# Layer-norm sums over partitions through four column groups of TensorE, with one product that adds the groups

**Profiler page.** One profiled execution on the slowest core, in us unless ns is written; L12 is line 12 of the kernel. 1 busy time (PEld: TensorE's weight loads), 2 busy tenths in 40 slices (PEclk: granted clock), 3 DMA queues, 4 the chain that ended last, 5 costly groups with the idle time before them and its releaser, 6 DMA issues.

```text
span 1673.5 us, 15769 instructions
## 1 busy us (share of the span) xinstructions
PE 1556.3 (93%) x5650; PEld 832.7 (50%) x5650; DVE 818.3 (49%) x1715; ACT 417.5 (25%) x973; POOL 221.6 (13%) x266
## 2 busy tenths in 40 slices
PE   5999999999999998999789999979999989599995
PEld 2446455445555555654444544444554654345442
DVE  2332255313986974723644243385947653433225
ACT  4112245314002275531200000052015812100002
POOL 2211000002000003211011011241000411111112
PEclk9999999999999998999889999989999999699998
DMA  7658400212023213402689899931101122399983
GB/s 286 205 178 301 152 1 1 79 52 99 0 101 110 92 51 131 171 1 76 213 290 361 329 367 358 329 144 51 51 0 50 51 101 83 119 347 345 364 294 145
DMA packets 158699, 271.00 MB, mean 162 GB/s; under 512 B 12804, under 2 KB 88212, under 8 KB 158612
## 3 DMA queue, kind: packets, MB, share of 16 engines
q1 hardware_dynamic: 143492, 217.30, 37.3%
q0 software_dynamic: 8064, 29.36, 4.8%
q10 hardware_dynamic: 7056, 23.21, 3.4%
HBM read 245.74 MB, written 24.12 MB: 161 GB/s over the span
## 4 chain that ended last, share of the span: by engine, by line
PE 84%; DVE 8%; ACT 4%; issue 3%; DMA 1%; POOL 0%; DVEq 0%; SPq 0%; ACTq 0%; POOLq 0%
PE psum L887 18%; PE psum L2110 15%; PE psum L372 12%; PE psum L2126 8%; PE psum L1676 7%; PE psum L631 4%; PE psum L288 2%; PE psum L2101 2%; PE psum L1292 2%; PE psum L1649 1%; PE psum L1324 1%; ACT arena L1374 1%; PE psum L299 1%; PE psum L615 1%; PE psum L1312 1%
## 5 line engine op out<-in xcount | busy, mean ns | idle before, releaser
L887 PE MATMUL psum<-arena 128*128 128x512 f32 (+1 forms) x864 | 297.9, 507 | 0.0
L372 PE MATMUL psum<-arena 128*128 128x512 f32 (+1 forms) x608 | 253.3, 574 | 2.3 <-DVE arena L685 1.2
L2110 PE MATMUL psum<-arena 128*128 128x512 f32 x576 | 252.8, 598 | 0.0
L887 PEld LDWEIGHTS psum<-arena 128*128 128x128 f32 x864 | 164.0, 191 | 134.1 <-issue 125.5
L372 PEld LDWEIGHTS psum<-arena 128*128 128x128 f32 x608 | 114.0, 190 | 135.9 <-issue 133.0
L2110 PEld LDWEIGHTS psum<-arena 128*128 128x128 f32 x576 | 110.4, 192 | 137.2 <-issue 137.2
L2126 PE MATMUL psum<-arena 128*128 128x512 f32 x288 | 131.0, 598 | 4.1 <-issue 3.0
L2155 ACT ACTIVATE arena<-psum 128x256 f32<-128x256 f32 x36 | 13.8, 383 | 415.3 <-PE psum L2110 415.3
L1676 PE MATMUL psum<-arena 128*128 128x512 f32 x256 | 111.6, 594 | 2.9 <-DVE arena L1598 2.0
L1076 DVE SCALAR_TENSOR_TENSOR arena<-arena 128x512 f32<-128x512 f32 x120 | 90.2, 752 | 4.3
L2126 PEld LDWEIGHTS psum<-arena 128*128 128x128 f32 x288 | 51.9, 190 | 59.8 <-issue 59.8
(11 more groups left out here) (333 smaller groups left out, 1961.9 us busy)
## 6 DMA issues: line engine op xcount, KB each, us to landing
arena<-in_w_ada SPq DMA_DIRECT2D x24, 2048.0 KB, 8.0
arena<-in_w_gate SPq DMA_DIRECT2D x36, 1024.0 KB, 6.4
arena<-in_w_up SPq DMA_DIRECT2D x36, 1024.0 KB, 10.0
arena<-in_w_down SPq DMA_DIRECT2D x36, 1024.0 KB, 10.6
arena<-in_w_in SPq DMA_DIRECT2D x16, 2048.0 KB, 8.6
expert_out<-arena ACTq DMA_DIRECT2D x32, 512.0 KB, 7.5
arena<-in_w_out SPq DMA_DIRECT2D x6, 2048.0 KB, 7.7
tokens<-arena ACTq DMA_DIRECT2D x10, 512.0 KB, 4.3
```

Of the source, the lines that this page charges most:

```text
L372: i = PE.matmul(ps[:, 0:width], xT[:, k, t * P:(t + 1) * P], w[:, k, cols:cols + width], start=k == 0, stop=k == KC - 1)
L887: i = PE.matmul(ps[:, 0:n], w[:, k, f * P:(f + 1) * P], hT[:, k, ts[0] * P:ts[0] * P + n], start=k == 0, stop=k == KC - 1)
L2110: i = PE.matmul(ps[:], gxT[s % 2][:, k, :], w_gu[s % 3][:, k, :], start=k == 0, stop=k == KC - 1)
```

**Old kernel.**

| what | value |
|---|---|
| time, median of three | 1672.99 us |
| the profiled execution: its time, its span | 1674.8 us, 1673.5 us |
| PE (TensorE) busy | 1556.3 us, 93% |
| DVE (VectorE) busy | 818.3 us, 49% |
| ACT (ScalarE) busy | 417.5 us, 25% |
| chain that ended last, by engine | PE 84%, DVE 8%, ACT 4%, issue 3%, DMA 1% |
| 505 to 590 us (layer 0, projection): PE, DVE, ACT busy | 85.00, 64.36, 21.20 us |
| 620 to 715 us (layer 0, state-space stage): PE, DVE, ACT busy | 87.50, 57.34, 56.00 us |

**Task.**

```python
def layer_norm(x, g, b):
    xf = x.astype(jnp.float32)
    mu = jnp.mean(xf, axis=-1, keepdims=True)
    var = jnp.mean(jnp.square(xf - mu), axis=-1, keepdims=True)
    y = (xf - mu) * lax.rsqrt(var + LN_EPS)
    return (y * g.astype(jnp.float32) + b.astype(jnp.float32)).astype(x.dtype)
```

**Modification.** The ones matrix is cut to 32 columns, and each of the four chunks goes to a column group of its own (32 partitions of the bank each), without accumulation. ScalarE copies the bank to SBUF, times 1/512. One more product adds the groups up: its weights are the first column of `group_sum` repeated 128 times, so that rows 0, 32, 64 and 96 are added and the result stands on all partitions. VectorE reads that total from PSUM: for the mean it subtracts it directly, for the variance it adds the epsilon to it. The totals stand later in TensorE's order: the mean's behind the first `xbc0` feature, the squares' in the middle of the second gate tile, and the context's behind the scan step's first states and ahead of the third step's.

```diff
-        def pe_token_rows(ps, xT, t, w, width, cols=0):
-            for k in range(KC):
+        def pe_token_rows(ps, xT, t, w, width, cols=0, ks=range(KC)):
+            for k in ks:
...
             for f in range(4):
                 pe_features(l, "xbc0", f)
+                if f == 0:
+                    pe_ln_total(l, 0, "ln_sum")
                 pe_ada(l, ada_in2(l), f)
...
-                pe_token_rows(claim("z", l, t), hT, t, slot(in2_slot["z"], 512), 512).then_inc(*fill("z", l, t))
+                ps = claim("z", l, t)
+                pe_token_rows(ps, hT, t, slot(in2_slot["z"], 512), 512, ks=range(4))
+                if n == 1:
+                    pe_ln_total(l, 0, "ln_square")
+                pe_token_rows(ps, hT, t, slot(in2_slot["z"], 512), 512, ks=range(4, KC)).then_inc(*fill("z", l, t))
                 if n == 0:
                     pe_ln_square(l, 0)
...
             act_chunks(l, range(4, 8))
-            act_ln_mean(l, 0)
+            act_ln_part(l, 0, "ln_sum")
...
                 ACT.activation(zs[:, t, :], bank("z", l, t)[:], AF.Silu).then_inc(*drain("z", l, t))
+                if n == 0:
+                    act_ln_part(l, 0, "ln_square")
                 if n == root_at:
                     act_ln_root(l, 0)
...
+        def pe_ln_part(ps, x, w):
+
+            for c in range(4):
+                i = PE.matmul(ps[32 * c:32 * c + 32, 0:w], ones[:, 0:32], x[:, c, :], start=True, stop=True)
+            return i
+
         def pe_ln_sum(l, n):
             x, w = ln_cy(l, n)
             PE.wait_ge(*at("conv", l, n))
-            ps = claim("ln_sum", l, n)
-            for c in range(4):
-                i = PE.matmul(ps[:, 0:w], ones, x[:, c, :], start=c == 0, stop=c == 3)
-            i.then_inc(*fill("ln_sum", l, n))
+            pe_ln_part(claim("ln_sum", l, n), x, w).then_inc(*fill("ln_sum", l, n))
...
+        def act_ln_part(l, n, name):
+            ACT.wait_ge(*at(name, l, n))
+            ACT.activation(mu[n], bank(name, l, n)[:, 0:ln_cy(l, n)[1]], AF.Copy, scale=1.0 / DC).then_inc(*drain(name, l, n))
+
+        def pe_ln_total(l, n, name):
+
             w = ln_cy(l, n)[1]
...
+            ps = claim(name + "_total", l, n)
+            PE.wait_ge(*at(name, l, n, "drained"))
+            PE.matmul(ps[:, 0:w], group_sum[:, 0:1].to_broadcast([P, P]), mu[n], start=True, stop=True).then_inc(*fill(name + "_total", l, n))
...
-            DVE.wait_ge(*at("ln_square", l, n))
-            DVE.tensor_scalar(rs[n], bank("ln_square", l, n)[:, 0:ln_cy(l, n)[1]], 1.0 / DC, LN_EPS, ALU.mult, ALU.add).then_inc(*drain("ln_square", l, n))
+            DVE.wait_ge(*at("ln_square_total", l, n))
+            DVE.tensor_scalar(rs[n], bank("ln_square_total", l, n)[:, 0:ln_cy(l, n)[1]], LN_EPS, None, ALU.add).then_inc(*drain("ln_square_total", l, n))
...
                 if n < len(full[l]) - 1:
                     pe_ln_sum(l, 1)
+                if n == 2 and len(full[l]) == 2:
+                    pe_ln_total(l, 1, "ln_square")
                 pe_states(l, t)
+                if n < len(full[l]) - 1:
+                    pe_ln_total(l, 1, "ln_sum")
...
             for n, t in steps:
+                if n == 2 and len(full[l]) == 2:
+                    act_ln_part(l, 1, "ln_square")
                 if t in mts[l]:
                     act_inner(l, t)
                 if n == 0 and len(full[l]) == 2:
-                    act_ln_mean(l, 1)
+                    act_ln_part(l, 1, "ln_sum")
```

More of the change, by code:

```diff
@@ L1162, in pe_ln_sum @@
             PE.wait_ge(*at("conv", l, n))
-            ps = claim("ln_sum", l, n)
-            for c in range(4):
-                i = PE.matmul(ps[:, 0:w], ones, x[:, c, :], start=c == 0, stop=c == 3)
-            i.then_inc(*fill("ln_sum", l, n))
+            pe_ln_part(claim("ln_sum", l, n), x, w).then_inc(*fill("ln_sum", l, n))
         def pe_ln_square(l, n):
-            w = ln_cy(l, n)[1]
[L1170 to L1178, removed]
+            PE.wait_ge(*at("ln_sq", l, n))
+            pe_ln_part(claim("ln_square", l, n), sqv[n], ln_cy(l, n)[1]).then_inc(*fill("ln_square", l, n))
+        def act_ln_part(l, n, name):
+            ACT.wait_ge(*at(name, l, n))
+            ACT.activation(mu[n], bank(name, l, n)[:, 0:ln_cy(l, n)[1]], AF.Copy, scale=1.0 / DC).then_inc(*drain(name, l, n))
@@ L1180, in dve_ln_centre @@
+        def pe_ln_total(l, n, name):
+            w = ln_cy(l, n)[1]
+            ps = claim(name + "_total", l, n)
+            PE.wait_ge(*at(name, l, n, "drained"))
+            PE.matmul(ps[:, 0:w], group_sum[:, 0:1].to_broadcast([P, P]), mu[n], start=True, stop=True).then_inc(*fill(name + "_total", l, n))
         def dve_ln_centre(l, n):
             x, w = ln_cy(l, n)
-            DVE.wait_ge(*at("ln_sum", l, n, "drained"))
-            DVE.tensor_tensor(x, x, mu[n].unsqueeze(1).to_broadcast([P, 4, w]), ALU.subtract).then_inc(*up("ln_means_taken", "ln_centred", l, n))
+            DVE.wait_ge(*at("ln_sum_total", l, n))
+            DVE.tensor_tensor(x, x, bank("ln_sum_total", l, n)[:, 0:w].unsqueeze(1).to_broadcast([P, 4, w]), ALU.subtract).then_inc(*drain("ln_sum_total", l, n))
@@ L1185, in act_ln_square @@
         def act_ln_square(l, n):
-            ACT.wait_ge(*at("ln_centred", l, n))
+            ACT.wait_ge(*at("ln_sum_total", l, n, "drained"))
             ACT.activation(sqv[n], ln_cy(l, n)[0], AF.Square).then_inc(*up("ln_squared", "ln_sq", l, n))
         def dve_ln_variance(l, n):
-            DVE.wait_ge(*at("ln_square", l, n))
-            DVE.tensor_scalar(rs[n], bank("ln_square", l, n)[:, 0:ln_cy(l, n)[1]], 1.0 / DC, LN_EPS, ALU.mult, ALU.add).then_inc(*drain("ln_square", l, n))
+            DVE.wait_ge(*at("ln_square_total", l, n))
@@ L1193, in act_ln_root @@
+            DVE.tensor_scalar(rs[n], bank("ln_square_total", l, n)[:, 0:ln_cy(l, n)[1]], LN_EPS, None, ALU.add).then_inc(*drain("ln_square_total", l, n))
         def act_ln_root(l, n):
-            ACT.wait_ge(*at("ln_square", l, n, "drained"))
+            ACT.wait_ge(*at("ln_square_total", l, n, "drained"))
             ACT.activation(rs[n], rs[n], AF.Sqrt).then_inc(*up("ln_rooted", "ln_root", l, n))
```

**Effect.** Faster: a run takes 0.66% less time than it did.

The changed kernel took 1661.98 us, the median of four runs (1659.94 to 1665.74), against 1673.57 us for the kernel before on the same chip (1672.51 to 1674.28). The ratio is 0.9934, 95% interval [0.9914, 0.9953]: 11.6 us faster between the medians, where the prediction had 4.8.

A forecast was written before the change was run, and what follows sets the result against it. It took TensorE to bound each layer's input projection up to the gate tiles, then ScalarE and VectorE until the state-space stage. Terms 3.3 + 1.7 - 0.2 = 4.8 us gave 1668.2 us, range 1662.5 to 1672.5.

The forecast's parts named there:

- layer 0's projection: Layer 0's input projection: both 512-wide sums lie before ScalarE's second gate tile, so the state-space stage starts 3.3 us earlier.
- the context's shorter sums: Layer 0's state-space stage: TensorE's context sums bring ScalarE's wait at 642.56 forward about 2.1 us, 1.7 net of the copy.
- layer 1: Layer 1's input projection: VectorE's variance waits for the total behind half a gate tile; no gain, perhaps 0.2 us lost.
- a doubt about the clock: State-space stage: splitting TensorE's 5.80 us idle could keep the clock up, some 5 us more; longer layer 1 idles cost 1 to 3.
- faster by over 0.2%: Whole kernel: the outcome of a gain above 0.2%, given chance 0.66; within 0.2% had 0.26, slower 0.08.
- shifted bank turns: State-space stage: with added ScalarE round trips they stall TensorE and lower its clock; kernel ends near 1677; slower had 0.08.

**Why the prediction was right in direction and short in size.**

The main cause. The kernel became 11.6 us faster (1673.57 to 1661.98) mostly because one PSUM bank was freed early, and not because the sums were made in column groups. TensorE's results take the PSUM banks in turn, and each waits until the last reader of its bank has drained it. Before, the diagonal products (16 small matmul instructions) of a step of the state-space scan in layer 0 were the seventh to take a bank after the context's squares' sum, in a turn of seven banks. They landed on its bank, so they waited 5.80 us until VectorE's variance, last in its order behind the next step's decay work, had drained that bank. Behind that idle the granted clock was 0.50 for 10.6 us. Together the step took 22.16 us before and 13.43 after. Four runs show it:

- With the sums as they were and one ScalarE copy that frees the bank early, the kernel took 1663.29 us against 1674.6, ratio 0.9934 [0.9917, 0.995], the same ratio as that of the whole change, 0.9934 [0.9914, 0.9953]. Its trace has 10.1 us less up to layer 0's output projection.
- With the whole change, but the diagonal products put back on the bank that the variance drains, it took 1670.57 us against 1674.25, only 3.7 us less than before.
- With the context's sums made as before and all 512-wide ones in column groups, it took 1671.63 us against 1674.25, only 2.6 us less.
- With no sum changed and one bank passed over ahead of the diagonal products, it took 1669.39 us against 1674.25, 4.9 us less. The 5.80 us of idle were gone, but the shifted turn brought a new wait of 3.35 us in the next step.

Right: layer 0's projection. The prediction took a 512-wide sum from 3.43 to 0.93 + 0.86 us and expected 3.3 us from two of them. Measured in the chain of waits were 1.00 + 0.86 us each, and 2.76 us for the stretch. The eight matmul instructions in column groups took 1.00 us where the eight full ones took 3.43, 3.4 times as fast. The Trainium skill's page TensorEngine Tiling (Array Packing), section "Theoretical Speedup", has up to 4 times for a dimension of at most 32; the trace is near that. The rest of the gap to 3.3 us lies right behind the two group sums: the products that follow them took 10.52 us instead of 10.32 and 0.98 instead of 0.79. Cutting the gate tile in two cost nothing (3.54 + 3.45 us, 6.99 before).

Close in size, but not a gain of its own: the context's shorter sums. The prediction had them bring ScalarE's copy of a modulation sum (642.56 us before, 635.78 after) forward by 2.1 us, less 0.4 us for the extra ScalarE copy, 1.7 net. The chain has 1.56 us up to that point. The extra copy took 0.37 us, and it lies behind that point, so 1.56 is to be set against 2.1. And with the bank freed by a copy alone, no sum changed, the kernel gained 10.1 us up to layer 0's output projection, where freeing it together with the shorter context sums gained 10.2: the 1.56 us come out as only about 0.1.

Right in sign, small: layer 1. The prediction had nothing gained and perhaps 0.2 us lost, since the total stands behind half a gate tile and VectorE's variance waits for it. The chain is 0.68 us longer there, three times what was allowed, for the same small lengthenings behind the group sums. The variance waited 3.44 us for the total, where it had waited 1.39 us for the sum.

Wrong: the step that failed is how the 5.80 us of idle ahead of the diagonal products was handled. The prediction saw that idle and the half clock behind it, left both out of its sum, and named them only as a doubt about the clock, to be helped by the idle being "split by a wait for ScalarE's copy". The idle was not split, it went away: its releaser was the variance, which the change moved to another bank. The missing term is 8.73 us. With it the sum is 2.76 + 1.56 + 8.73 - 0.68 = 12.4 us, against 11.6 us between the medians. So the forecast of "faster by over 0.2%" came true mostly by luck: the terms it was built on gave 2.76 + 1.56 - 0.68 = 3.6 us in the chain, and the kernel with only the 512-wide sums changed stood at a ratio of 0.998.

The way it could have ended without gain was named with the right mechanism, "shifted bank turns", though it was put in the state-space stage. With the context's sums alone changed the same 10.1 us were gained in the scan stage and 10.1 us were lost among the experts, because two more results in the turn put an expert's product on the bank of the modulation sums, which VectorE drained late (7.18 us of idle, then the clock at 0.53): 1674.73 us against 1674.25, ratio 1.0 [0.9991, 1.001]. With that bank handed back later it took 1665.44 us against 1674.6. The whole change puts four more results into the turn ahead of the experts, and its trace has no such wait. The prediction did not work that turn out, so this was luck as well.

What stays open: the runs do not price idle and clock separately, since wherever that idle went the clock stayed up in that step. From the traces of before and after, the products behind the idle took 11.05 us at 0.50 and 5.84 us at 1.00, so about 5.2 us went with the clock; the idle's own 5.80 us is offset in part by new waits of the changed kernel.

**What to carry to other kernels.**

Where buffers are handed out in turn, a change that adds or drops one claim moves every later user to another buffer, and its time is first of all what those users then wait for. Look for waits whose releaser is the reader of an unrelated earlier result (here VectorE's variance ahead of diagonal products): that is a buffer being freed and not data arriving, and an early copy by an engine that has time may be worth more than shorter arithmetic: here one copy of 0.36 us gave 11.3 us, and the shorter 512-wide sums 2.6. Judge such a change by a run that keeps the arithmetic and moves only the buffer, and by one that does the reverse, or the credit goes to the wrong part.

**What the runs showed of the hardware that was not expected.**

An idle of TensorE costs more than its length here, once nearly twice as much. After 5.80 us of idle the granted clock was 0.50 over the next 10.6 us of nearly full work, after a stall of some 4.7 us with the diagonal products pinned (0.55 us busy between 643 and 648 us) 0.52 over 10.7 us, and after 7.18 us among the experts 0.53 over 6 us. After 3.35 us of idle, with one bank passed over, it was 0.68 over the next 5.4 us. Idles of 0.67 and 0.76 us in the same step of the changed kernel left it at 1.00. Apart from the change, the clock between 300 and 330 us was 0.94 in six of the eight profiled executions and 1.00 in two, with the same instructions there. Layer 0's first sum began at 512.17 to 512.73 us in the six and at 509.67 and 509.97 in the two, some 2.5 us earlier.
